# A two-layer decoder trunk on one core: softplus and the first T sums placed right behind the last block of h, and the last mixed result of layer 1 placed ahead of a pair of weight sums

## The chip, the cores and the metric

The kernel runs on one core of one Trainium2 chip. The metric is the device time of one execution in microseconds (us). Five engines of the core take part: TensorE (PE in the profile, with its weight loads as PEld), VectorE (DVE), ScalarE (ACT), GpSimd (POOL) and SyncE (SP, which only issues transfers). Each works through its own list of instructions in the order in which it was written; they meet only at semaphores.

## The reference, cut to what matters

```python
def even_mixer(h, ...):                 # layer 0
    xa, ga, gb_post, gc_pre, v, gb = jnp.split(h @ w_in, EVEN_SPLITS, axis=-1)
    ya = rg_lru(causal_dwconv(xa, conv_w, conv_b), w_a, b_a, w_x, b_x, lam)
    yb = gb_post * causal_dwconv(gc_pre * v, sc_conv_w)
    return jnp.concatenate([ya * silu(ga), yb * silu(gb)], axis=-1) @ w_out

def rg_lru(x, ...):                     # the decay needs softplus(-lam), 1024 numbers
    log_a = -8.0 * r * jax.nn.softplus(-lam)
    ...

def odd_mixer(h, ...):                  # layer 1
    v, g = jnp.split(h @ w_in, 2, axis=-1)
    pooled = ...                        # trailing means over 2, 4, 8, 16 positions, four groups
    mixed = einsum('bsgc,gcd->bsgd', pooled - vg, w_grp) + b_grp
    return (mixed * scale * silu(g)) @ w_out

for layer in range(2):
    h = rmsnorm(x, norm_g[layer]) * (1 + scale) + shift      # shift, scale, gate from c
    x = x + gate * mixer(h)
return rmsnorm(x, final_g)
```

Everything is float32, with 1024 positions and a model width of 1024.

## The kernel before

Each float32 product is made of three passes on PE. An operand is split into an upper part (rounded by ACT, `split_hi` and its like) and the rest (subtracted by DVE, `split_lo` and its like); the passes are upper times upper, upper times lower, lower times upper. PE runs one long written order of matmuls of 128 x 512, and everything else exists to feed it.

**The start of layer 0.** The input h of layer 0 is made in eight blocks of 128 channels. ACT scales a block, ACT rounds it, and DVE subtracts (`low_h`, L1644), which counts the semaphore `h_ready` up by one. PE multiplies each finished block with the weights of head 0's first three projections (xa, gc, v), and after the eighth it goes on with `project(("ga", 0))`, which waits only for the lower part of the ga weights (`split_lo(("ga", 0))`, an L1517 on DVE), then with the gate products r and i, then gbp, then gb. Ahead of gb PE waits for `sga_done`, which DVE's `gate_a(0)` (L1777) gives: the banks of ga must have been read by then.

From head 1 on, projections are made in pairs by Strassen-like sums (`pair`). They need sums and differences of blocks of h, the T sums: T1 and T3 on POOL (`t1_and_t3(kp)`, L918 and L919) and T2 and T4 on DVE (`t2_and_t4(kp)`, L1597 and L1600), for kp = 0 to 3; then their upper parts on ACT and their lower parts on DVE (`low_t`, L1607). POOL starts on kp = 2 only when `low_t(0, 0)` is done, because the buffers of T1 and T3 are used again.

**Softplus** of the 1024 numbers of `lam` lies on DVE as 18 tiny instructions of 128 x 8 (L1688 to L1702), all but the last followed by a wait for itself. It needs an exponential that ACT takes behind the last block of h (`lam_exp`), which itself waits for two tiny DVE instructions (L1680, L1681). Its user is ACT's `decay_tanh(0)`, far behind.

**The turn to the output of layer 1.** PE runs the last four mixing products M0 to M3 of the last group and goes straight into pass A of the output projection. DVE's `mixed(3, m)` (L2135) reads the banks of M0 to M3 and so frees them. Pass A's first step writes eight banks in turn, and the last two of them, for block 3, wait for `mixed(3, 3)`. In the same place DVE also makes sums of the output weights (`t2_and_t4_out`, L2267 and L2271, from POOL's L933 and L935) for the paired products of pass B, and the lower parts of the weights (L1517) and of y (L1584) for each of pass A's eight steps.

Of the kernel before, what the change touches and what calls it, by code (L numbers as in the profile page):

```python
# [13 lines left out]
KB = D // P  # L14
# [106 lines left out]
def build(nc, x, columns, mod_first, mod_second, mod_gate, mod_b, hy_in, gate_w, hy_w_out, pool_in, grp_w,  # L121
# [99 lines left out]
    HI = {unit: n + 1 for n, unit in enumerate(SPLIT)}  # L221
# [21 lines left out]
    with ExitStack() as ctx:  # L243
# [633 lines left out]
        @block.gpsimd  # L877
        def _(pool):
            nc.gpsimd.memset(ident[:, :], 0.0).then_inc(const_step, 1)
            nc.gpsimd.memset(ones[:, :], 1.0).then_inc(const_step, 1)  # L880
            nc.gpsimd.memset(cst[:, 0:1], EPS).then_inc(const_step, 1)
            nc.gpsimd.memset(cst[:, 1:2], TINY).then_inc(const_step, 1)
            nc.gpsimd.iota(pos[:, :], [[1, PAD]], base=1, channel_multiplier=0).then_inc(const_step, 1)
            pool.wait_ge(const_step, 5)
            nc.gpsimd.affine_select(out=ident[:, :], in_=ident[:, :], compare_op=ALU.not_equal, fill=1.0, base=0,
                                    pattern=[[-1, P]], channel_multiplier=1).then_inc(const_step, 1)
            def raw_blocks(q, which):
                return raw[:, raw_at((("R1", "R2")[which], q)), :].rearrange("p (k two n) -> p two k n", two=2, n=P)

            def sums_of_weights(q):  # L890

                first, second = raw_at(("R1", q)), raw_at(("R2", q))
                even, odd = (ssum[:, n, :].rearrange("p (k n) -> p k n", k=KP) for n in range(2))
                a11, a12 = (raw_blocks(q, 0)[:, n, :, :] for n in range(2))
                a21, a22 = (raw_blocks(q, 1)[:, n, :, :] for n in range(2))
                pool.wait_ge(raw_in[second], raw_landed(("R2", q)))
                if q:
                    pool.wait_ge(lo_done, HI["p", q - 1, 4])
                nc.gpsimd.tensor_tensor(even, a21, a22, ALU.add).then_inc(s_ready, 1)  # L899
                pool.wait_ge(raw_in[first], raw_landed(("R1", q)))  # L900
                if q:
                    pool.wait_ge(lo_done, HI["p", q - 1, 5])
                pool.wait_ge(s_ready, 4 * q + 1)
                nc.gpsimd.tensor_tensor(odd, even, a11, ALU.add).then_inc(s_ready, 1)  # L904
                pool.wait_ge(lo_done, HI["p", q, 2])
                pool.wait_ge(s_ready, 4 * q + 2)
                nc.gpsimd.tensor_tensor(even, odd, a12, ALU.add).then_inc(s_ready, 1)  # L907
                pool.wait_ge(lo_done, HI["p", q, 3])
                pool.wait_ge(s_ready, 4 * q + 3)
                nc.gpsimd.tensor_tensor(odd, a21, a11, ALU.add).then_inc(s_ready, 1)  # L910

            def t1_and_t3(kp):

                if kp >= 2:
                    pool.wait_ge(t_lo, 3 * (kp - 1))
                pool.wait_ge(hhi_ready, 2 * kp + 2)
                even, odd = hx(2 * kp), hx(2 * kp + 1)
                nc.gpsimd.tensor_tensor(t_sum(0, kp, 0), even[:, S1], even[:, S2], ALU.subtract).then_inc(t13_added, 1)  # L918
                nc.gpsimd.tensor_tensor(t_sum(0, kp, 2), odd[:, S2], even[:, S2], ALU.subtract).then_inc(t13_added, 1)  # L919

            pool.wait_ge(lo_done, HI["ga", 0])
            for kp in range(KP):
                t1_and_t3(kp)
            for q in range(3 * (HEADS - 1)):
                sums_of_weights(q)

            for q in range(Q["V23", 0], OUT):
                sums_of_weights(q)

            for kp in range(KP):  # L930
                pool.wait_ge(out_in[kp], 32)
                blocks = whole_x[kp]
                nc.gpsimd.tensor_tensor(blocks[:, XOPS["T1"], 1, :], blocks[:, XOPS["B11"], 1, :],  # L933
                                        blocks[:, XOPS["B12"], 1, :], ALU.subtract).then_inc(t13_added, 1)
                nc.gpsimd.tensor_tensor(blocks[:, XOPS["T3"], 1, :], blocks[:, XOPS["B22"], 1, :],  # L935
                                        blocks[:, XOPS["B12"], 1, :], ALU.subtract).then_inc(t13_added, 1)
            for q in range(OUT, len(PAIRS)):
                sums_of_weights(q)
# [566 lines left out]
        def _(dve):  # L1505
# [7 lines left out]
            def split_lo(unit):  # L1513

                at, es = raw_at(unit), E_AT[unit]
                dve.wait_ge(hi_done, HI[unit])
                nc.vector.tensor_tensor(flat(w_lo[:, es:es + 2, :]), raw[:, at, :],  # L1517
                                        flat(w_hi[:, es:es + 2, :]).bitcast(F32), ALU.subtract).then_inc(lo_done, 1)
# [72 lines left out]
            def t2_and_t4(layer, kp):  # L1591

                odd = hx(2 * kp + 1)
                t1, t2, t4 = (t_sum(layer, kp, n) for n in (0, 1, 3))
                at = 2 * (KP * layer + kp)
                dve.wait_ge(t13_added, at + 1)
                nc.vector.scalar_tensor_tensor(out=t2, in0=t1, scalar=-1.0, in1=odd[:, S2], op0=ALU.mult,  # L1597
                                               op1=ALU.subtract).then_inc(t24_added, 1)
                dve.wait_ge(t24_added, at + 1)
                nc.vector.scalar_tensor_tensor(out=t4, in0=t2, scalar=-1.0, in1=odd[:, S1], op0=ALU.mult,  # L1600
                                               op1=ALU.subtract).then_inc(t24_added, 1)
# [82 lines left out]
            def softplus():  # L1684
                e, ratio, square, series, result = (sps[:, n, :] for n in (1, 2, 3, 4, 5))
                terms = 9
                dve.wait_ge(lam_exp, 1)
                step(nc.vector.tensor_scalar(series, e, 2.0, None, ALU.add))  # L1688
                step(nc.vector.reciprocal(ratio, series))
                step(nc.vector.tensor_tensor(ratio, ratio, e, ALU.mult))  # L1690
                step(nc.vector.tensor_tensor(square, ratio, ratio, ALU.mult))
                step(nc.vector.tensor_scalar(series, square, 1.0 / (2 * terms + 1), None, ALU.mult))
                for n in range(terms - 1, 0, -1):
                    step(nc.vector.scalar_tensor_tensor(out=series, in0=series, scalar=1.0 / (2 * n + 1), in1=square,
                                                        op0=ALU.add, op1=ALU.mult))
                step(nc.vector.scalar_tensor_tensor(out=series, in0=series, scalar=1.0, in1=ratio, op0=ALU.add,
                                                    op1=ALU.mult))
                step(nc.vector.tensor_scalar(result, v("lam", 0, HEADS), -1.0, 0.0, ALU.mult, ALU.max))
                step(nc.vector.scalar_tensor_tensor(out=result, in0=series, scalar=2.0, in1=result, op0=ALU.mult,
                                                    op1=ALU.add))  # L1700
                step(nc.vector.tensor_scalar(c8[:, 0, :], result, LRU_C, None, ALU.mult))
                nc.vector.tensor_scalar(c8[:, 1, :], result, -LRU_C, None, ALU.mult).then_inc(softplus_ready, 1)  # L1702
# [31 lines left out]
            def low_g(i):  # L1734
                dve.wait_ge(g_hi_done, i + 1)
                nc.vector.tensor_tensor(g_lo[:, :], raw_g[:, :], g_hi[:, :].bitcast(F32), ALU.subtract)\
                  .then_inc(g_lo_done, 1)
# [86 lines left out]


            low_g(0)
            split_lo(("ga", 0))
            for n in range(3):
                tap(0, n)
# [1 line left out]
            low_xc(0)  # L1831
            gated_v(0)
            split_lo(("gb", 0))
            t2_and_t4(0, 0)
            t2_and_t4(0, 1)
            low_t(0, 0)
            softplus()
            low_t(0, 1)
            for n in range(2):
                short_tap(0, n)  # L1840
# [291 lines left out]
            def mixed(n, m):  # L2132
                dve.wait_ge(*full((f"M{m}", n)))
                dve.wait_ge(gate_done, GB * n + m + 1)
                nc.vector.scalar_tensor_tensor(out=gb_[:, m, :], in0=area((f"M{m}", n)),  # L2135
                                               scalar=v("pool_b", GB * GORDER[n] + m), in1=gb_[:, m, :],
                                               op0=ALU.add, op1=ALU.mult).then_inc(mixed_done, 1)
# [147 lines left out]
            t2_and_t4_out(0)  # L2285
            step_splits(first[1])
            mixed(n, 2)
            t2_and_t4_out(1)
            mixed(n, 3)

            def add_rows(q, which):

# [478 lines left out]
```

## Time and profile before

| what | value |
|---|---|
| median of 3 runs | 1277.48 us (1277.18 to 1278.58) |
| the profiled execution, own time | 1278.88 us |
| its span, first to last instruction | 1276.7 us |
| PE busy | 1256.1 us (98%), 5572 matmuls |
| DVE busy | 976.4 us (76%) |
| ACT busy | 642.5 us (50%) |
| POOL busy | 313.0 us (25%) |
| mean granted TensorE clock | 0.994 of full |

How to read it: PE is busy nearly throughout, so the time is PE's work plus the few places where it stands still. A busy share of 76% on DVE says little by itself; what matters is whether DVE finishes an item before PE comes to it. A matmul's record lasts longer (0.39 us) than the distance to the next one (about 0.23 us), because matmuls are pipelined.

### The profile page before, as it was taken

Reading aid. Unit: us, or ns where it says so; the run is one execution under the profiler, and the core shown is the slowest. Engines: PE = TensorE matmul, PEld = TensorE weight load, DVE = VectorE, ACT = ScalarE, POOL = GpSimd, SP = SyncE. Lnnn points to the kernel's source line nnn. Section 1 sums busy time; section 2 is a strip of 40 time slices with the busy share of each in tenths; the row PEclk is TensorE's granted clock in tenths of the full one; section 3 lists DMA queues with packets and bytes.
Section 4 is the critical chain, followed back from the end, with each engine's and each line's share of the span. In section 5 each row is a group of like instructions: output and inputs, shape, how many; then the busy total and the mean of one; then the engine's idle time right before and its main releaser. Section 6 shows DMA issues by size and latency. Waiting matters only on the chain.

```text
span 1276.7 us, 15259 instructions
## 1 busy us (share of the span) xinstructions
PE 1256.1 (98%) x5572; PEld 1035.2 (81%) x5572; DVE 976.4 (76%) x1146; ACT 642.5 (50%) x905; POOL 313.0 (25%) x182
## 2 busy tenths in 40 slices
PE   6999999999999999999999999999999999999997
PEld 6877888888888888888878888888888888888886
DVE  6799888888878787767577598758748647897677
ACT  8655646464646464545567474243243234443352
POOL 0043444353434433000000023133133131413200
PEclk8999999999999999999999999999999999999999
DMA  8412332312222231598857202321321212882053
GB/s 349 172 47 87 104 112 75 116 71 99 86 100 90 96 137 46 216 382 272 309 169 271 83 17 67 115 83 34 110 74 47 96 70 82 296 281 67 17 182 131
DMA packets 60976, 167.83 MB, mean 131 GB/s; under 512 B 5859, under 2 KB 21347, under 8 KB 60902
## 3 DMA queue, kind: packets, MB, share of 16 engines
q1 hardware_dynamic: 60902, 166.86, 36.6%
q8 instruction: 45, 0.74, 0.2%
q14 instruction: 29, 0.24, 0.1%
HBM read 141.66 MB, written 25.17 MB: 131 GB/s over the span
## 4 chain that ended last, share of the span: by engine, by line
PE 90%; DVE 8%; issue 2%; ACT 1%; DMA 0%; DVEq 0%; SPq 0%; ACTq 0%
PE psum L2360 30%; PE psum L2362 29%; PE psum L2361 29%; DVE w_lo L1517 1%; DVE whole_x L1962 1%; DVE X L1607 1%; PE psum L2507 1%; DVE whole_x L1657 0%; PE psum L2544 0%; DVE bufs L1747 0%; DVE gb_ L2135 0%; DVE w_lo L1539 0%; DVE late L1600 0%; PE psum L2553 0%; DMA whole_x<-in_x 0%
## 5 line engine op out<-in xcount | busy, mean ns | idle before, releaser
L2360 PE MATMUL psum<-X,w_hi 128*128 128x512 f32 x1252 | 489.3, 391 | 5.4 <-DVE X L1644 4.1
L2361 PE MATMUL psum<-X,w_hi 128*128 128x512 f32 x1252 | 488.0, 390 | 0.0
L2362 PE MATMUL psum<-X,w_lo 128*128 128x512 f32 x1252 | 487.9, 390 | 0.0
L2360 PEld LDWEIGHTS psum<-X,w_hi 128*128 128x128 f32 x1252 | 235.6, 188 | 56.7 <-DVE X L1644 4.4
L2361 PEld LDWEIGHTS psum<-X,w_hi 128*128 128x128 f32 x1252 | 235.7, 188 | 49.0 <-issue 0.2
L2362 PEld LDWEIGHTS psum<-X,w_lo 128*128 128x128 f32 x1252 | 235.6, 188 | 48.9
L970 ACT ACTIVATE w_hi<-ssum 128x512 fp32r<-128x512 f32 x156 | 97.1, 626 | 143.2 <-PE psum L2362 111.4
L1517 DVE TENSOR_TENSOR w_lo<-raw,w_hi 128x1024 fp32r<-128x1024 f32 x82 | 102.2, 1247 | 77.4 <-ACT w_hi L948 77.1
L1539 DVE TENSOR_TENSOR w_lo<-ssum,w_hi 128x512 fp32r<-128x512 f32 x156 | 131.2, 849 | 25.6 <-ACT w_hi L970 24.9
L899 POOL TENSOR_TENSOR ssum<-raw 128x512 f32<-128x512 f32 x39 | 71.7, 1838 | 305.7 <-DMA raw<-in_pool_in 245.1
L907 POOL TENSOR_TENSOR ssum<-ssum,raw 128x512 f32<-128x512 f32 x39 | 61.3, 1573 | 346.4 <-DVE w_lo L1539 346.4
L948 ACT ACTIVATE w_hi<-raw 128x1024 fp32r<-128x1024 f32 x82 | 86.4, 1055 | 101.4 <-PE psum L2362 59.3
L910 POOL TENSOR_TENSOR ssum<-raw 128x512 f32<-128x512 f32 x39 | 84.8, 2175 | 83.1 <-DVE w_lo L1539 83.0
L904 POOL TENSOR_TENSOR ssum<-ssum,raw 128x512 f32<-128x512 f32 x39 | 67.6, 1733 | 54.2 <-DVE w_lo L1539 52.0
L1531 DVE TENSOR_TENSOR w_lo<-raw,w_hi 128x1024 fp32r<-128x1024 f32 x39 | 49.1, 1259 | 26.2 <-ACT w_hi L959 26.0
L2360 PE MATMUL psum<-w_hi,y_hi 128*128 128x512 f32 x128 | 49.9, 390 | 0.6 <-DVE gb_ L2135 0.6
L2127 DVE SCALAR_TENSOR_TENSOR gb_<-gb_,vec,win 128x1024 f32<-128x1024 f32 x16 | 20.5, 1283 | 38.3 <-ACT win L1347 38.3
L2361 PE MATMUL psum<-w_lo,y_hi 128*128 128x512 f32 x128 | 49.8, 389 | 0.0
L2362 PE MATMUL psum<-w_hi,y_lo 128*128 128x512 f32 x128 | 49.8, 389 | 0.0
L2360 PE MATMUL psum<-d_hi,w_hi 128*128 128x512 f32 x128 | 49.8, 389 | 0.0
L2361 PE MATMUL psum<-d_lo,w_hi 128*128 128x512 f32 x128 | 49.8, 389 | 0.0
L2362 PE MATMUL psum<-d_hi,w_lo 128*128 128x512 f32 x128 | 49.8, 389 | 0.0
(267 smaller groups left out, 1960.9 us busy)
## 6 DMA issues: line engine op xcount, KB each, us to landing
raw<-in_hy_in SPq DMA_DIRECT2D x48, 512.0 KB, 4.2
raw<-in_hy_w_out SPq DMA_DIRECT2D x48, 512.0 KB, 5.3
raw<-in_pool_in SPq DMA_DIRECT2D x32, 512.0 KB, 4.4
aux<-in_mod_gate SPq DMA_DIRECT2D x16, 512.0 KB, 3.6
y_dram<-bufs SPq DMA_DIRECT2D x16, 512.0 KB, 2.7
raw<-in_mod_second SPq DMA_DIRECT2D x16, 512.0 KB, 5.9
y_dram<-gb_ SPq DMA_DIRECT2D x16, 512.0 KB, 2.9
raw<-in_pool_w_out SPq DMA_DIRECT2D x16, 512.0 KB, 5.9
```

The source lines that it names most:

```text
L899: nc.gpsimd.tensor_tensor(even, a21, a22, ALU.add).then_inc(s_ready, 1)
L904: nc.gpsimd.tensor_tensor(odd, even, a11, ALU.add).then_inc(s_ready, 1)
L907: nc.gpsimd.tensor_tensor(even, odd, a12, ALU.add).then_inc(s_ready, 1)
L910: nc.gpsimd.tensor_tensor(odd, a21, a11, ALU.add).then_inc(s_ready, 1)
L948: nc.scalar.activation(flat(w_hi[:, es:es + 2, :]), raw[:, at, :], ACT.Copy).then_inc(hi_done, 1)
L970: nc.scalar.activation(w_hi[:, es, :], ssum[:, op % 2, :], ACT.Copy).then_inc(hi_done, 1)
L1517: nc.vector.tensor_tensor(flat(w_lo[:, es:es + 2, :]), raw[:, at, :], flat(w_hi[:, es:es + 2, :]).bitcast(F32), ALU.subtract).then_inc(lo_ ...
L1531: ins = nc.vector.tensor_tensor(w_lo[:, es:es + 2, :].rearrange("p two (k n) -> p two k n", k=KP), raw_blocks(q, 0), w_hi[:, es:es + 2, :] ...
L1539: ins = nc.vector.tensor_tensor(w_lo[:, es, :], ssum[:, op % 2, :], w_hi[:, es, :].bitcast(F32), ALU.subtract)
L2360: nc.tensor.matmul(out_, whi, xhi, start=first, stop=False, skip_group_check=check)
L2361: nc.tensor.matmul(out_, whi, xlo, start=False, stop=False, skip_group_check=check)
L2362: return nc.tensor.matmul(out_, wlo, xhi, start=False, stop=last, skip_group_check=check)
```

## The change

```diff
@@ POOL, ahead of the four t1_and_t3(kp) @@
-            pool.wait_ge(lo_done, HI["ga", 0])
+            pool.wait_ge(h_ready, KB)
             for kp in range(KP):
                 t1_and_t3(kp)
@@ DVE, behind the last block of h of layer 0 @@
             low_g(0)
+            softplus()
+            t2_and_t4(0, 0)
             split_lo(("ga", 0))
             for n in range(3):
                 tap(0, n)
...
             low_xc(0)
             gated_v(0)
             split_lo(("gb", 0))
-            t2_and_t4(0, 0)
             t2_and_t4(0, 1)
             low_t(0, 0)
-            softplus()
             low_t(0, 1)
@@ DVE, at the start of pass A of layer 1 @@
             t2_and_t4_out(0)
             step_splits(first[1])
             mixed(n, 2)
+            mixed(n, 3)
             t2_and_t4_out(1)
-            mixed(n, 3)
```

No instruction is added or removed, and no DMA is moved. POOL's four pairs of sums wait for the eighth block of h where they waited for the lower part of the ga weights.

On DVE, at the start of layer 0, the order before reads as follows, from `low_g(0)` (L1736) on; L1517 is `split_lo`, L1747 are the taps of the first convolution, L1597 and L1600 are `t2_and_t4`.

```order
L1736 TENSOR_TENSOR g_lo<-raw_g,g_hi 128x256
L1517 TENSOR_TENSOR w_lo<-raw,w_hi 128x1024
L1747 SCALAR_TENSOR_TENSOR bufs<-psum,vec,bufs 128x1023
L1747 SCALAR_TENSOR_TENSOR bufs<-psum,vec,bufs 128x1022
L1747 SCALAR_TENSOR_TENSOR bufs<-psum,vec,bufs 128x1021
L1517 TENSOR_TENSOR w_lo<-raw,w_hi 128x1024
L1752 TENSOR_TENSOR xc_lo_<-bufs,xc_hi_ 128x1024
```

After the change the same stretch on DVE reads as follows (L1688 to L1702 are softplus).

```order
L1736 TENSOR_TENSOR g_lo<-raw_g,g_hi 128x256
L1688 TENSOR_SCALAR sps<-sps 128x8
L1689 RECIPROCAL sps<-sps 128x8
L1690 TENSOR_TENSOR sps<-sps 128x8
L1691 TENSOR_TENSOR sps<-sps 128x8
L1692 TENSOR_SCALAR sps<-sps 128x8
L1694 SCALAR_TENSOR_TENSOR sps<-sps 128x8 x8
...
L1702 TENSOR_SCALAR c<-sps 128x8
L1597 SCALAR_TENSOR_TENSOR bufs<-bufs,whole_x 128x512
L1600 SCALAR_TENSOR_TENSOR late<-bufs,whole_x 128x512
L1517 TENSOR_TENSOR w_lo<-raw,w_hi 128x1024
```

Eighteen tiny instructions and two of 512 columns now stand between `low_g(0)` and the lower part of the ga weights.

At the start of layer 1's pass A, DVE's order changes like this (L2135 is `mixed`, L2267 and L2271 are `t2_and_t4_out`, L1517 and L1584 the splits of a step).

```order
 L1517 TENSOR_TENSOR w_lo<-raw,w_hi 128x1024
 L1584 TENSOR_TENSOR y_lo<-y_raw,y_hi 128x512
-L2135 SCALAR_TENSOR_TENSOR gb_<-psum,vec,gb_ 128x1024
+L2135 SCALAR_TENSOR_TENSOR gb_<-psum,vec,gb_ 128x1024 x2
 L2267 SCALAR_TENSOR_TENSOR whole_x<-whole_x 128x512
 L2271 SCALAR_TENSOR_TENSOR whole_x<-whole_x 128x512
-L2135 SCALAR_TENSOR_TENSOR gb_<-psum,vec,gb_ 128x1024
 L1517 TENSOR_TENSOR w_lo<-raw,w_hi 128x1024
 L1584 TENSOR_TENSOR y_lo<-y_raw,y_hi 128x512
```

The two `mixed` now stand side by side, and the two sums of the output weights come behind both.

## Rows read from the trace of the kernel before

**Rows 1.** Waits of PE over the span: us in total, times, longest.
```profile
PE psum L2360 <- DVE bufs L1777: 0.9, 1, 0.9
PE psum L2360 <- DVE gb_ L2135: 0.6, 1, 0.6
```

**Rows 2.** DVE timeline from 53 us: start, us, instruction, idle before it and releaser.
```profile
53.87 1.23 DVE L1644 TENSOR_TENSOR X<-whole_x,X 128x1024 fp32r<-128x1024 f32 x1 [1.27 <-ACT X L1078]
...
55.21 0.17 DVE L1681 TENSOR_TENSOR sps<-sps,vec 128x8 f32<-128x8 f32 x1
56.03 0.43 DVE L1736 TENSOR_TENSOR g_lo<-raw_g,g_hi 128x256 fp32r<-128x256 f32 x1 [0.65 <-ACT g_hi L1087]
60.93 1.23 DVE L1517 TENSOR_TENSOR w_lo<-raw,w_hi 128x1024 fp32r<-128x1024 f32 x1 [4.47 <-ACT w_hi L948]
```

**Rows 3.** PE timeline around the first matmul of ga (62.30).
```profile
62.05 0.39 PE L2362 MATMUL psum<-X,w_lo 128*128 128x512 f32 x1
62.30 0.47 PE L2360 MATMUL psum<-X,w_hi 128*128 128x512 f32 x1
```

**Rows 4.** DVE timeline, T sums and softplus where they stood.
```profile
71.56 0.68 DVE L1597 SCALAR_TENSOR_TENSOR bufs<-bufs,whole_x 128x512 f32<-128x512 f32 x1
...
72.88 0.69 DVE L1597 SCALAR_TENSOR_TENSOR bufs<-bufs,whole_x 128x512 f32<-128x512 f32 x1
...
76.45 1.04 DVE L1690 TENSOR_TENSOR sps<-sps 128x8 f32<-128x8 f32 x1
77.53 1.21 DVE L1691 TENSOR_TENSOR sps<-sps 128x8 f32<-128x8 f32 x1
78.77 0.17 DVE L1692 TENSOR_SCALAR sps<-sps 128x8 f32<-128x8 f32 x1
...
81.48 1.29 DVE L1607 TENSOR_TENSOR X<-bufs,X 128x512 fp32r<-128x512 f32 x2
```

**Rows 5.** POOL timeline: the first T sum, and the fifth and sixth.
```profile
62.24 1.30 POOL L918 TENSOR_TENSOR bufs<-whole_x 128x512 f32<-128x512 f32 x1 [60.46 <-DVE w_lo L1517]
...
76.18 1.29 POOL L918 TENSOR_TENSOR bufs<-whole_x 128x512 f32<-128x512 f32 x1 [7.89 <-DVE X L1607]
77.43 1.29 POOL L919 TENSOR_TENSOR aux<-whole_x 128x512 f32<-128x512 f32 x1
```

**Rows 6.** DVE and PE timelines at the first matmul of gb.
```profile
86.72 1.21 DVE L1777 TENSOR_TENSOR bufs<-bufs,psum 128x1024 f32<-128x1024 f32 x1
...
87.98 0.50 PE L2360 MATMUL psum<-X,w_hi 128*128 128x512 f32 x1 [0.94 <-DVE bufs L1777]
```

**Rows 7.** DVE and POOL timelines at the start of pass A of layer 1.
```profile
1105.85 0.68 DVE L2267 SCALAR_TENSOR_TENSOR whole_x<-whole_x 128x512 f32<-128x512 f32 x1
1106.57 1.67 DVE L2271 SCALAR_TENSOR_TENSOR whole_x<-whole_x 128x512 f32<-128x512 f32 x1
1108.15 1.27 DVE L2135 SCALAR_TENSOR_TENSOR gb_<-psum,vec,gb_ 128x1024 f32<-128x1024 f32 x1
...
1105.86 1.82 POOL L933 TENSOR_TENSOR whole_x<-whole_x 128x512 f32<-128x512 f32 x1
```

**Rows 8.** DVE busy in one stretch of pass A, and DVE and PE timelines behind it.
```profile
1109.35:1138.00 28.65, 28.57 (x25) 1.00 0.96 335
...
1137.31 0.68 DVE L1584 TENSOR_TENSOR y_lo<-y_raw,y_hi 128x512 fp32r<-128x512 f32 x1
...
1138.63 0.39 PE L2362 MATMUL psum<-w_hi,y_lo 128*128 128x512 f32 x1
1138.86 0.39 PE L2360 MATMUL psum<-w_hi,y_hi 128*128 128x512 f32 x1
```

**Rows 9.** Stretches: us, busy us (count) of PE, PEld, DVE, ACT, POOL, granted clock, DMA.
```profile
23.00:25.00 2.00, 0.09 (x1) 0.01 (x1) 1.62 (x5) 1.52 (x3) 0.00 (x0) 1.00 1.02 385
25.00:27.10 2.10, 0.00 (x0) 0.00 (x0) 1.21 (x2) 2.10 (x3) 0.00 (x0) 0.52 1.01 390
27.10:32.00 4.90, 4.83 (x12) 3.86 (x13) 4.28 (x5) 2.85 (x3) 0.00 (x0) 0.51 0.60 242
```

## The prediction, made before the changed kernel ran

> **What bounds the kernel now.** The page comes first: PE is busy for 98% of the span, so a change pays only where PE stands still. The list of PE's waits comes next. Behind the start of the kernel it has two entries above half a microsecond: 0.9 us for `gate_a(0)` and 0.6 us for a `mixed` [rows 1]. The change touches both places. Third, the timelines around these two places and around the first matmul of ga, which is where work is put that was not there; and last, the stretches with the granted clock.
>
> The reader is to see one thing above all: at the first matmul of ga there is no wait in the list, and hardly any slack either. The matmul ahead of it starts at 62.05 [rows 3]; ordinary neighbours are 0.23 us apart (1138.63 to 1138.86 [rows 8]), so PE was free for ga at 62.28. The lower part of the ga weights ended at 60.93 + 1.23 = 62.16 [rows 2], and ga started at 62.30. That is a cover of about 0.1 us. DVE's idle time of 4.47 us ahead of that split [rows 2] looks like a free place for 4.5 us of work; it is free for that much and no more.
>
> **The change part by part: softplus and the first T sums.** What is moved into the gap: 18 steps of softplus and one `t2_and_t4`. From L1692 to the instruction behind softplus, 14 steps, it is 81.48 - 78.77 = 2.71 us [rows 4], 0.19 each, so 18 undisturbed steps are 3.5 us. One `t2_and_t4` is 72.88 - 71.56 = 1.32 us [rows 4]. Together 4.8 us. DVE is done with `low_g(0)` at 56.46 [rows 2], so undisturbed the ga split would start at 61.3 where it started at 60.93: 0.35 us later. This is the lower end.
>
> But they will be disturbed. Two of the 18 steps, L1690 and L1691, took 1.04 and 1.21 us and ended at 77.49 and 78.74 [rows 4]; POOL's two sums of that time ended at 77.47 and 78.72 [rows 5]. So a tiny DVE instruction with two SBUF operands stood still until POOL's running sum was over, and POOL's next sum got in between it and the next such step.
>
> The same edit starts POOL earlier. It started 0.08 us behind the event it waited for (62.24 after 62.16), and the eighth `low_h` ends at 53.87 + 1.23 = 55.10 [rows 2], so its first sum now starts at about 55.18. Four sums run 1.25 us apart [rows 5], to about 60.3, or 60.5 with one DVE instruction of 0.3 us between them. This is exactly the time in which softplus is to run. Walking through it, if POOL takes the port first: L1681, due at 55.21, is held to 56.5. ACT's exponential and `g_hi` hang on it, and `low_g(0)` comes 0.65 us behind its end [rows 2], at 57.15; it is held by the second sum to 57.7 and ends at 58.0. L1690 is held by the third sum to 59.25, L1691 by the fourth to 60.5. The other 14 steps take 2.75, to 63.3, `t2_and_t4` 1.3, and the ga split starts at 64.6. If L1681 gets in ahead of POOL: `low_g(0)` is held by the first sum and ends at 56.8, L1690 is held to 58.05, L1691 to 59.3, the first L1694 to 60.55, 12 steps are left (2.3), and the ga split starts at 64.2. So it is 3.3 to 3.7 us late. I take 3.5, and the cover of 0.1 is made up for by the restart: a first matmul behind a wait takes 0.50 us and not 0.39 [rows 6]. **PE loses 3.5 us at ga** (bounds 0.35 and 3.75).
>
> The Trainium skill ("SBUF — State Buffer", section "Who interferes with whom") states a rule against this edit: VectorE with two SBUF inputs and GpSimd reading SBUF take turns on one port pair, and the loser waits for the whole instruction. The two rows above agree. The page adds that a tensor_scalar can contend as well, which no row here shows at 128 x 8; by that, L1688 or L1692 could also be held, which would make the ga split about 0.2 us later and the sum below +2.0 where it is +1.8.
>
> What comes back: at gb PE waits for `gate_a(0)`, which ended at 86.72 + 1.21 = 87.93 [rows 6]. DVE's list ahead of it has the same work in all, about 4.8 us of it now ahead of ga; the lower T parts and the short taps will still take turns with POOL. Even if all of the 3.5 us stayed with DVE, `gate_a(0)` would end no later than 87.93, as the 4.8 us that no longer stand behind ga outweigh them, while PE comes to gb 3.5 us later than before. So this wait goes: 0.94, plus the 0.16 by which a matmul's record outlasts the step to the next (0.39 - 0.23), plus the slow restart of 0.1, **1.2 us back**. Behind it the list of waits has nothing more than 0.2 us at a time; PE is later than before and DVE earlier, so no new wait follows. `decay_tanh(0)` finds softplus done.
>
> **The change part by part: the mixed result.** `mixed(3, 3)` moves to the place where L2267 began, 1105.85, and ends at 1107.1 where it ended at 1109.42 [rows 7]. PE's wait of 0.60 goes, with the same additions: 0.87. Now the two sums of weights are later by 1.2. DVE's work in sum is the same, but POOL runs sums there too (the one of 1105.86 and one more behind it), and L2271 took 1.67 where its like takes 0.69 [rows 4, 7]. By the same turns, L2267 or L2271 ends between 1109.5 and 1109.7 where `mixed` had ended at 1109.42: 0.15 to 0.35 later. What is late next is the lower part of y of pass A's step 7. DVE is busy for 28.57 of the 28.65 us up to it, it ends at 1137.99, and PE needed it at 1138.86 [rows 8]. With PE 0.87 earlier and DVE 0.15 to 0.35 later, the cover of 0.87 is used up and a wait of up to 0.4 us opens. ACT's rounding of the second quarter of the out-weights is 1.2 us later too, but DVE takes it up only behind the splits of two more steps. I take **0.5 us back** (bounds 0.4 and 0.9).
>
> **Sum.** +3.5 - 1.2 - 0.5 = +1.8 us. Against the profiled execution that is 1278.88 + 1.8 = 1280.7; it was 1.4 us above the median of the runs shown, so the predicted median is 1277.48 + 1.8 = **1279.3 us**. For this case alone the bounds of the terms give +1.2 to +2.15, 1278.7 to 1279.6. A measurement of this kernel tells 0.2%, 2.6 us, from no change; this lies within it.
>
> **The rivals.** *A, the forecast.* PE stalls at ga for about 3.5 us and gets 1.7 back. Chance 0.43.
>
> *B, slower: the stall also lowers the clock.* In the longest stop that the profile has, PE did nothing from 23.1 to 27.1; the granted clock was 1.00 for the first two microseconds and 0.52 behind them, and the 12 matmuls behind it ran at 0.51 until 32 (that is 1.2 where 2.4 GHz is full) [rows 9], 0.40 us each and not 0.23, 2.1 us lost. The stop at gb, 0.94 us, lowered nothing. The new stop, with 3.3 us between the end of one matmul and the start of the next, lies between these two and nearer to the long one; against it, PE is fully busy up to the stop here, and had only one-column matmuls ahead of the long one. Price: a third to the whole of the 2.1; I take 1.5. Then +3.3 us, 1280.8 (+2.4 to +4.3). It decides as soon as the clock is lowered for over 2 us of work. The Trainium skill ("TensorE: Matmul & The Clock Gate", section "Part 1: The HAM clock gate") says that the reduced clock is the default and activity releases it, which is on this rival's side. Chance 0.35.
>
> *C, faster by less than can be told: no holding.* Softplus runs undisturbed, because POOL comes later or the port is not what held L1690. Then +0.3 - 1.2 - 0.5 = -1.4 us, 1276.1 (down to -1.8). For it speaks only that two rows are few. Chance 0.15.
>
> The remaining 0.07 is for a term that I don't see, on either side.
>
> **How the numbers follow.** Faster by over 0.2% (below 1274.9) is in none of the three cases; 0.04 for the unseen. Within 0.2%: nearly all of A, all of C, a tenth of B: 0.58. Slower by over 0.2% (above 1280.0): most of B, the upper edge of A and some of the unseen: 0.38. The range goes from C with its full gain, 1275.7, to B with most of its price, 1281.2.
>
> **What the next profile would show.** POOL's first sum at 55.2. L1690 and L1691 at about 1.1 us each, ending with a POOL sum. The ga split at 64 to 65, and in the list of PE's waits a new entry of about 3.3 us for L1517 at the first matmul of ga. The entries for L1777 and L2135 gone; a small one for L1584 near 1138. In the stretch from 66 to 70 the granted clock: 1.00 by A, lower by B. I would be wrong if the ga split started before 62, if POOL's early sums were not held and did not hold, or if PE waited somewhere between 90 and 1100 where it did not before.

## The result, and the profile after

The changed kernel takes 1279.95 us (median of 17 runs, 1278.69 to 1282.63); the kernel before takes 1277.67 us over as many runs (1276.51 to 1279.35). The ratio is 1.0020, with a 95% interval of 1.0013 to 1.0026: slower by 1.7 to 3.3 us, an amount at the edge of the 0.2% that the prediction called no change. The profiled execution took 1280.53 us, with a span of 1278.4 us.

The list of what PE waited for comes first (us in total, times, longest). These are its lines behind the start of the kernel:

```profile
PE psum L2360 <- DVE w_lo L1517: 3.6, 1, 3.6
...
PE psum L2360 <- DVE y_at_r L1584: 0.4, 2, 0.2
```

Both entries of [rows 1] are gone, and one of 3.6 us has come: the first matmul of ga waits for the lower part of its weights. The DVE timeline shows how that part came to be late (start, us, instruction; compare [rows 2, 4]):

```profile
55.25 1.28 DVE L1681 TENSOR_TENSOR sps<-sps,vec 128x8 f32<-128x8 f32 x1
57.18 0.85 DVE L1736 TENSOR_TENSOR g_lo<-raw_g,g_hi 128x256 fp32r<-128x256 f32 x1 [0.65 <-ACT g_hi L1087]
57.96 1.25 DVE L1688 TENSOR_SCALAR sps<-sps 128x8 f32<-128x8 f32 x1
59.24 0.20 DVE L1689 RECIPROCAL sps<-sps 128x8 f32<-128x8 f32 x1
59.48 0.97 DVE L1690 TENSOR_TENSOR sps<-sps 128x8 f32<-128x8 f32 x1
60.49 0.17 DVE L1691 TENSOR_TENSOR sps<-sps 128x8 f32<-128x8 f32 x1
...
64.72 1.22 DVE L1517 TENSOR_TENSOR w_lo<-raw,w_hi 128x1024 fp32r<-128x1024 f32 x1
```

And the POOL timeline of the same stretch:

```profile
55.22 1.29 POOL L918 TENSOR_TENSOR bufs<-whole_x 128x512 f32<-128x512 f32 x1 [53.44 <-DVE X L1644]
56.46 1.29 POOL L919 TENSOR_TENSOR aux<-whole_x 128x512 f32<-128x512 f32 x1
57.71 1.46 POOL L918 TENSOR_TENSOR bufs<-whole_x 128x512 f32<-128x512 f32 x1
59.15 1.29 POOL L919 TENSOR_TENSOR aux<-whole_x 128x512 f32<-128x512 f32 x1
```

The two lists are to be read against each other. L1681 works on eight columns and took 0.17 us before; now it ends at 56.53, as POOL's first sum ends at 56.51. L1736 ends at 58.03, 0.28 behind the second sum; L1688 ends at 59.21, where the third ends at 59.17; L1690 at 60.45, where the fourth ends at 60.44. One DVE instruction is held by each POOL sum. L1689, a reciprocal of one operand, ran for its 0.20 us inside the fourth sum and was not held; the first step behind the four sums, L1691, takes 0.17 again. The fourteen steps from L1692 on and `t2_and_t4` run undisturbed, and the ga split starts at 64.72 where it started at 60.93.

PE's timeline at ga, the stop and what follows it, and then the last matmul ahead of gb and the first of gb (compare [rows 3, 6]):

```profile
62.10 0.39 PE L2362 MATMUL psum<-X,w_lo 128*128 128x512 f32 x1
66.08 0.76 PE L2360 MATMUL psum<-X,w_hi 128*128 128x512 f32 x1 [3.60 <-DVE w_lo L1517]
...
69.53 0.40 PE L2362 MATMUL psum<-X,w_lo 128*128 128x512 f32 x1
...
91.99 0.39 PE L2362 MATMUL psum<-X,w_lo 128*128 128x512 f32 x1
92.22 0.39 PE L2360 MATMUL psum<-X,w_hi 128*128 128x512 f32 x1
```

And the stretches (us, then busy us and count of PE, PEld, DVE, ACT, POOL, then the granted clock and DMA):

```profile
63.00:66.00 3.00, 0.00 (x0) 0.00 (x0) 2.90 (x7) 0.90 (x1) 0.00 (x0) 1.00 0.00 0
66.00:68.00 2.00, 1.92 (x5) 1.56 (x6) 1.96 (x2) 0.00 (x0) 0.00 (x0) 0.50 0.39 57
68.00:70.00 2.00, 2.00 (x8) 1.57 (x7) 1.97 (x3) 0.20 (x1) 0.00 (x0) 0.65 0.50 205
70.00:72.00 2.00, 2.00 (x10) 1.68 (x9) 2.00 (x2) 2.00 (x3) 0.00 (x0) 1.00 0.10 16
```

The start of ga lies 3.98 us behind its neighbour, where it was 0.25: 3.7 us lost. Then the clock is 1.2 and not 2.4 GHz until about 69.4. The ninth matmul of ga starts 3.45 us behind the first; eight steps of 0.23 are 1.8, so another 1.6 us is lost. At gb PE goes on in its usual step of 0.23: the stop of 0.94 us is gone.

At the end of pass A the other end of the change shows, in DVE's and PE's timelines (compare [rows 8]):

```profile
1139.59 0.68 DVE L1584 TENSOR_TENSOR y_lo<-y_raw,y_hi 128x512 fp32r<-128x512 f32 x1
...
1139.91 0.39 PE L2362 MATMUL psum<-w_hi,y_lo 128*128 128x512 f32 x1
1140.41 0.47 PE L2360 MATMUL psum<-w_hi,y_hi 128*128 128x512 f32 x1
```

The lower part of y of step 7 ends at 1140.27, and PE, which could have started at 1140.14, starts at 1140.41. The list of waits does not name this one; with the slow restart it costs about 0.4 us.

Both kernels run the same 5572 matmuls in the same order, so the start of each can be set against the start of the same one before. This is what the profiled execution of the changed kernel lost (+) or gained (-) from place to place, in us, beside the terms of the forecast:

| place | measured | forecast |
|---|---|---|
| the stop at ga | +3.7 | +3.5 |
| lowered clock behind it | +1.6 | 0 |
| gb | -1.2 | -1.2 |
| head 1 (100 to 133 us before) | -1.3 | 0 |
| small places from there to 1080 us | -0.6 | 0 |
| block 3 of pass A (L2135) | -0.9 | -0.9 |
| step 7 of pass A | +0.4 | +0.4 |
| sum | +1.7 | +1.8 |

It is one execution of each; the medians lie 2.3 us apart. What was gained in head 1 are three small waits of the profile before. The list of waits has two of them, and the third follows at 130.10:

```profile
110.19 0.47 PE L2360 MATMUL psum<-X,w_hi 128*128 128x512 f32 x1 [0.15 <-ACT bufs L994]
118.90 0.47 PE L2360 MATMUL psum<-X,w_hi 128*128 128x512 f32 x1 [0.23 <-DVE bufs L1568]
```

### The profile page after: what moved, and what is told of

The parts are those of the page before. It is cut to its first block, busy times and chain, and to the rows that moved or that the text cites. A ratio compares the mean times of both kernels' runs of the same rounds, so it can differ in the third digit from the quotient of the medians.

```text
span 1278.4 us, 15259 instructions
## 1 busy us (share of the span) xinstructions
PE 1256.1 (98%) x5572; PEld 1036.5 (81%) x5572; DVE 977.0 (76%) x1146; ACT 643.2 (50%) x905; POOL 312.7 (24%) x182
## 4 chain that ended last, share of the span: by engine, by line
PE 92%; DVE 5%; ACT 1%; issue 1%; DMA 0%; DVEq 0%; SPq 0%; ACTq 0%
PE psum L2360 30%; PE psum L2361 30%; PE psum L2362 30%; DVE whole_x L1962 1%; DVE whole_x L1628 1%; PE psum L2507 1%; DVE X L1644 1%; DVE w_lo L1517 0%; DVE late L1628 0%; DVE whole_x L1657 0%; PE psum L2544 0%; ACT w_hi L948 0%; DMA whole_x<-in_x 0%; ACT whole_x L1075 0%; PE psum L2553 0%
## 5 line engine op out<-in xcount | busy, mean ns | idle before, releaser
L1517 DVE TENSOR_TENSOR w_lo<-raw,w_hi 128x1024 fp32r<-128x1024 f32 x82 | 105.5, 1287 | 71.2 <-ACT w_hi L948 71.0
L1531 DVE TENSOR_TENSOR w_lo<-raw,w_hi 128x1024 fp32r<-128x1024 f32 x39 | 48.7, 1248 | 26.2 <-ACT w_hi L959 25.9
```

What stands on the lines that cost most here:

```text
L1531: ins = nc.vector.tensor_tensor(w_lo[:, es:es + 2, :].rearrange("p two (k n) -> p two k n", k=KP), raw_blocks(q, 0), w_hi[:, es:es + 2, :] ...
```

## The experiments

All ratios are against the kernel before on the same chip, with a 95% interval. 1 us is 0.0008.

**The two parts apart.** The first run puts only `mixed(3, 3)` ahead:

```diff
             mixed(n, 2)
+            mixed(n, 3)
             t2_and_t4_out(1)
-            mixed(n, 3)
```

> Only mixed(3,3) is put ahead of the second pair of out-weight sums; the start of layer 0 is as before. By the theory that the wait at block 3 goes and the cover at step 7 is used up: the PE wait for L2135 (0.60 us) is gone, a wait of 0.2 to 0.4 us for L1584 opens near 1138, and the time is 0.4 to 0.7 us less than before. By the rival that nothing is late next: 0.87 us less and no gap near 1138. No change in the granted clock.

Measured: 1277.14 us, ratio 1.0002 (0.9991 to 1.0012). The expected gain of 0.4 to 0.7 us cannot be told from nothing by the times. In the profile the wait for L2135 is gone, and no gap opened at step 7, so the rival read the profile better; but the wait was not always there to be won: in the profiles of three kernels in which `mixed(3, 3)` stands where it stood before (the next two, and the one with POOL alone early) the list of waits has no L2135 either. Here is the list of the next one, whole but for the start:

```profile
PE psum L2360 <- DVE w_lo L1517: 3.6, 1, 3.6
...
PE psum L2360 <- DVE y_at_r L1584: 1.1, 4, 0.4
```

That run has only the part at the start of layer 0:

```diff
-            pool.wait_ge(lo_done, HI["ga", 0])
+            pool.wait_ge(h_ready, KB)
...
             low_g(0)
+            softplus()
+            t2_and_t4(0, 0)
             split_lo(("ga", 0))
```

> Only the part at the start of layer 0 (POOL's early wait, softplus and the first T2 and T4 ahead of the ga weights); mixed(3,3) stands as before. By the theory that the stall at ga and the clock behind it are the loss: PE waits 3.6 us at the first matmul of ga, the clock falls to half for some 3 us behind it, the wait for L1777 is gone, and the time is 2.5 to 4 us more than before, more than the whole change costs. By the rival that the loss comes from the end part: no more than 1 us from before.

Measured: 1280.99 us, ratio 1.0026 (1.0016 to 1.0037), 2.0 to 4.7 us above before. The stall is 3.6 us, and the clock is 0.50 from 64.5 to 67 and 0.85 from 67 to 69:

```profile
64.50:67.00 2.50, 2.42 (x6) 1.97 (x7) 2.43 (x3) 0.00 (x0) 0.00 (x0) 0.50 0.53 162
```

The whole loss lies in this part. This kernel has the old order at pass A, and yet PE stands at step 7 as in the whole change, 0.3 us beyond its step of 0.23:

```profile
1139.21 0.39 PE L2362 MATMUL psum<-w_hi,y_lo 128*128 128x512 f32 x1
1139.73 0.47 PE L2360 MATMUL psum<-w_hi,y_hi 128*128 128x512 f32 x1
```

**Softplus without POOL.** Only softplus moves; POOL waits for the ga weights as before, and `t2_and_t4(0, 0)` stays.

```diff
             low_g(0)
+            softplus()
             split_lo(("ga", 0))
...
             low_t(0, 0)
-            softplus()
             low_t(0, 1)
```

> Only softplus is moved ahead of the ga weights; POOL waits as before for them, and T2 and T4 stay where they were. By the theory that POOL's sums hold softplus: with POOL still asleep the 18 steps take 3.6 us, from 56.4 to 60.0, fit into DVE's idle 4.47 us, and the ga split starts at 60.9 as before; no stall at ga, full clock, the wait for L1777 gone: 1.2 us less than before, up to 2.5 us less if the small stalls of head 1 go as well. By the rival that the moved DVE work is too long by itself, or that two small-operand steps take over 1 us without POOL: the split starts at 61.5 or later and PE stalls for over 0.5 us.

Measured: 1274.76 us, ratio 0.9985 (0.9973 to 0.9996), 0.5 to 3.4 us under before. DVE's timeline:

```profile
54.80 0.17 DVE L1681 TENSOR_TENSOR sps<-sps,vec 128x8 f32<-128x8 f32 x1
55.62 0.43 DVE L1736 TENSOR_TENSOR g_lo<-raw_g,g_hi 128x256 fp32r<-128x256 f32 x1 [0.66 <-ACT g_hi L1087]
55.97 0.17 DVE L1688 TENSOR_SCALAR sps<-sps 128x8 f32<-128x8 f32 x1
...
56.40 0.17 DVE L1690 TENSOR_TENSOR sps<-sps 128x8 f32<-128x8 f32 x1
...
59.43 0.17 DVE L1702 TENSOR_SCALAR c<-sps 128x8 f32<-128x8 f32 x1
60.52 1.23 DVE L1517 TENSOR_TENSOR w_lo<-raw,w_hi 128x1024 fp32r<-128x1024 f32 x1 [0.92 <-ACT w_hi L948]
```

The 18 steps take 3.6 us (55.97 to 59.60) without POOL, and 0.92 us of DVE's idle time is left. Neither L1517 nor L1777 is in this kernel's list of waits. So the gap was large enough for softplus; it was not for softplus held by POOL with a `t2_and_t4` behind it.

**Softplus and the mixed result.** The two edits of the first and the third run together.

```diff
             low_g(0)
+            softplus()
             split_lo(("ga", 0))
...
             mixed(n, 2)
+            mixed(n, 3)
             t2_and_t4_out(1)
-            mixed(n, 3)
```

> Softplus alone ahead of the ga weights, POOL's wait and T2 and T4 as before, and mixed(3,3) ahead of the second pair of out-weight sums. If both gains stand side by side: the sum of the two runs that make one edit each, 1.6 to 3.2 us less than before, faster than both kernels. If the gains hide each other, no better than softplus alone.

Measured: 1275.03 us, ratio 0.9983 (0.9972 to 0.9995). Faster than both kernels, and no different from softplus alone; its list of waits has a line of its own at step 7:

```profile
PE psum L2360 <- DVE y_lo L1584: 0.5, 1, 0.5
```

**POOL early alone.** DVE's order is that of before; only POOL's wait is the new one.

```diff
-            pool.wait_ge(lo_done, HI["ga", 0])
+            pool.wait_ge(h_ready, KB)
```

> Only POOL's wait is changed to the eighth block of h; DVE's order is as before, softplus where it stood. By the theory that POOL's turns with DVE set the times: the tiny L1681 is held to 56.5 and low_g to 58.0, but the ga split still starts at 60.9 because DVE had idle time, so no stall at ga; the subtraction for xc_lo behind it is no longer held (1.1 us less), and the wait for L1777 shrinks or goes: 0.5 to 1.2 us less than before. By the rival that an early POOL is itself what costs PE: a stall at ga of over 1 us and a time above before.

Measured: 1277.07 us, ratio 0.9990 (0.9982 to 0.9999), 0.1 to 2.3 us under before. L1681 takes 1.28 us and `low_g` 0.86, as in the whole change, but DVE still has idle time ahead of the ga split. L1777 is gone from the list of waits here too. `xc_lo` is no longer held; the last row is the one of the kernel before, beside a POOL sum of 66.01 to 68.29:

```profile
59.55 1.23 DVE L1517 TENSOR_TENSOR w_lo<-raw,w_hi 128x1024 fp32r<-128x1024 f32 x1 [2.97 <-ACT w_hi L948]
...
65.73 1.23 DVE L1752 TENSOR_TENSOR xc_lo_<-bufs,xc_hi_ 128x1024 fp32r<-128x1024 f32 x1
...
67.11 2.26 DVE L1752 TENSOR_TENSOR xc_lo_<-bufs,xc_hi_ 128x1024 fp32r<-128x1024 f32 x1
```

An early POOL cost PE nothing here, where DVE had room.

**Two early sums and not four.** The whole change, but POOL goes on waiting after its first pair.

```diff
             pool.wait_ge(h_ready, KB)
-            for kp in range(KP):
+            t1_and_t3(0)
+            pool.wait_ge(lo_done, HI["ga", 0])
+            for kp in range(1, KP):
                 t1_and_t3(kp)
```

> The whole change, but POOL makes only the first pair of T1 and T3 early and waits for the ga weights with the other three pairs. By the theory that each early POOL sum holds one DVE step: low_g is done at 58.0 and softplus runs undisturbed, the ga split starts at 62.8 where it started at 64.7, PE stalls 1.8 us at ga and not 3.6; if a shorter stop leaves the clock at full, the time is within 0.5 us of before; if the clock falls all the same, 1.5 to 2 us above before. By the rival that the amount of moved work alone sets the stall: 3.6 us as in the whole change.

Measured: 1276.57 us, ratio 0.9987 (0.9976 to 0.9997): 0.4 to 3.1 us under before, where at most 0.5 us to either side was expected. The list of waits, a row of DVE's timeline and a stretch (this file's lines are two further on, so that L1690 is the L1688 of the others):

```profile
PE psum L2362 <- DVE w_lo L1519: 1.7, 1, 1.7
...
56.61 0.16 DVE L1690 TENSOR_SCALAR sps<-sps 128x8 f32<-128x8 f32 x1
...
64.00:67.00 3.00, 3.00 (x15) 2.47 (x14) 2.96 (x3) 0.44 (x1) 1.33 (x2) 1.00 0.44 161
```

The same DVE order, with two POOL sums fewer, stalls PE for 1.7 us and not for 3.6: the moved work costs 1.7 with the first two sums, the other two sums cost 1.9. The tensor_scalar that the third sum held for 1.25 us takes 0.16 where no sum runs. The clock stayed at full from 60 to 70. The moved work with no early sum at all was not run, so the forecast's lower bound of 0.35 us stays an estimate.

**PE kept at work while it waits.** The whole change, with matmuls whose results nobody reads.

```diff
             pe.wait_ge(modv0_ready, 2 * DIRECT)
+            for n in range(14):
+                nc.tensor.matmul(area(("ga", 0), HALVES[0]), h_half(0, 0, 0)[:, 0:P], h_half(1, 0, 0), start=True, stop=True,
+                                 skip_group_check=True)
             project(("ga", 0))
```

> The whole change, with 14 extra matmuls of 128 x 512 ahead of the first one of ga, whose results nobody reads (they go to a bank that ga overwrites), so that PE works while it waits. By the theory that the stop lowers the clock in most runs: the stall stays at 3.6 us from the last useful matmul to the first of ga, the granted clock behind it stays at full, and the time is 1 to 1.7 us less than that of the whole change. By the rival that the clock falls seldom or its price is small: equal to the whole change within 0.5 us.

> The whole change once more, beside the three others on the same chip. 2 to 2.6 us above before as in its first timing; in the profile a stall of 3.6 us at ga, and the clock at half for about 3 us behind it if the stop lowers it each time, at full if that was chance.

Measured, on the same chip and in turns: with the 14 matmuls 1278.17 us, ratio 1.0003 (0.9994 to 1.0012); the whole change without them 1281.22 us, ratio 1.0026 (1.0016 to 1.0035). The ga weights come no earlier in the first; 14 useless matmuls make it 3.0 us faster by the medians, where 1 to 1.7 us were expected. The stretches of the first:

```profile
63.00:65.00 2.00, 1.65 (x8) 1.03 (x6) 1.97 (x4) 0.00 (x0) 0.00 (x0) 1.00 0.00 0
65.00:67.00 2.00, 2.00 (x9) 1.63 (x10) 1.97 (x2) 0.00 (x0) 0.00 (x0) 1.00 0.40 133
67.00:69.00 2.00, 2.00 (x10) 1.67 (x9) 1.96 (x3) 0.19 (x1) 0.00 (x0) 1.00 0.32 129
```

And those of the second:

```profile
61.00:65.00 4.00, 0.38 (x2) 0.21 (x2) 3.77 (x10) 1.61 (x2) 0.00 (x0) 0.89 0.00 0
65.00:67.00 2.00, 2.00 (x5) 1.61 (x6) 1.96 (x2) 0.00 (x0) 0.00 (x0) 0.50 0.61 160
67.00:69.00 2.00, 2.00 (x6) 1.52 (x5) 1.96 (x3) 0.47 (x1) 0.00 (x0) 0.50 0.25 102
69.00:71.00 2.00, 2.00 (x6) 1.52 (x6) 2.00 (x3) 2.00 (x4) 0.00 (x0) 0.52 0.31 41
```

And PE's timeline of the second, its first matmul of ga and the fifteenth:

```profile
64.82 0.77 PE L2360 MATMUL psum<-X,w_hi 128*128 128x512 f32 x1 [3.62 <-DVE w_lo L1517]
...
70.93 0.41 PE L2362 MATMUL psum<-X,w_lo 128*128 128x512 f32 x1
```

Full clock throughout in the one, half clock until 71 in the other. In all three profiles with the stop of 3.6 us the clock fell, for stretches of different length: in this second one 14 steps take 6.11 us and not 3.2, so 2.9 us are lost, where the first lost 1.6 and the run with the start alone 1.5. The mean granted clock is on record for every run: 0.991 to 0.993 in nine of the ten of the whole change and 0.994 in the tenth, 0.994 to 0.996 in the eleven with the 14 matmuls, and 0.994 to 0.996 in 30 of the 32 of the kernel before on that chip. So the clock very likely fell in nearly all of the ten runs.

**A stop in between.** Five useless matmuls and not 14.

```diff
-            for n in range(14):
+            for n in range(5):
```

> As the run with 14 extra matmuls ahead of ga, but with 5, so that PE stands still for about 2.5 us between the last of them and the first of ga (3.6 us without them, 0.4 with 14; 1.7 in the run with the first pair alone, where the clock stayed at full). If a stop of 2.5 us already lowers the clock: half clock behind the stop and a time like that of the whole change, 2 to 3 us above before. If not: full clock and a time like that with 14, within 0.5 us of before.

Measured: 1279.52 us, ratio 1.0021 (1.0011 to 1.0032), with runs from 1277.40 to 1284.71. The profile shows a stop of 2.41 us and full clock behind it, and it is of the shortest execution of the twelve (a row of PE's timeline, then a stretch):

```profile
64.78 0.50 PE L2360 MATMUL psum<-X,w_hi 128*128 128x512 f32 x1 [2.41 <-DVE w_lo L1517]
...
64.50:67.00 2.50, 2.22 (x10) 1.81 (x11) 2.46 (x3) 0.00 (x0) 0.00 (x0) 1.00 0.41 103
```

Six of the twelve lie under 1279, six over 1280. The mean granted clock of the five longest, from 1280.88 up, is 0.990 to 0.993; in the other seven it is 0.995 or 0.996, and in the 17 runs of the kernel before on that chip never under 0.994. So after a stop of 2.4 us the clock probably fell in five runs of twelve. No profile of one of the five was taken, so that it fell at this place is not shown.

## Why the prediction was right, and where it was not

The time of 1279.95 lies in the range, and the change was forecast as a small loss within 0.2%; it is a loss of about 0.2%. Point by point:

- **No cover at ga: right.** PE had 0.1 us, and the ga split, put at 64.2 to 64.6, started at 64.72. The loss of 3.5 us measured 3.7.
- **POOL's sums hold the tiny steps: right, and shown.** Case C, no holding, is refuted by the rows above. The runs show the cause: without POOL the 18 steps take 3.6 us and fit the gap, and with two sums fewer and the same DVE order the stop is 1.9 us shorter. Of the two walks it was the one with POOL first, with one difference: the third sum held L1688, a tensor_scalar, and not L1690. The Trainium skill ("SBUF — State Buffer", section "Who interferes with whom") had said that tensor_scalar can contend; the row of 1.25 us agrees, and that of 0.16 us in the run with two early sums shows the same step where no sum runs.
- **The wait at gb comes back: right.** L1777 is gone from the list, in the whole change and with softplus alone, and PE gets 1.2 us back there, as forecast. Softplus alone is 0.5 to 3.4 us faster than before; in its profile gb gives 1.2 of that and head 1 another 1.3.
- **The mixed result: wrong.** "I take 0.5 us back" rested on a wait that was in one profile. The edit alone measures 1.0002, the two together no better than softplus alone, and three profiles with the old order show no such wait. DVE's list ahead of `mixed(3, 3)` is held by POOL's out-weight sums more or less from profile to profile: the six instructions between the second `mixed` and the third take 9.5 us in the profile before and 8.0 to 8.2 us in those three. That the table's two last terms agree with the forecast is therefore luck. The wait at step 7 that was foreseen is in four profiles of seven with the new order (the whole change twice, 0.4 and 0.6 us with the slow restart; softplus with the mixed result, 0.7; two early sums, 0.4) and also in one of four with the old order (the start alone, 0.4), so that the edit opens it is not shown.
- **The clock: the wrong case was called likelier.** Case A, full clock behind the stop, had 0.43; case B 0.35. The clock fell in each of three profiles, and the price of 1.5 us that B put on it measured 1.5, 1.6 and 2.9. B's time of 1280.8 still lies above the measured median of 1279.95. (Its lower bound of +2.4 does not follow in the way of its upper one, 2.15 + 2.1: from 1.2 and a third of 2.1 it would be +1.9. Nothing else rests on it.)
- **Head 1: a return that the sum put at nothing.** "Nothing more than 0.2 us at a time" was read from the list as nothing to be had there. The three small waits of head 1 with their slow restarts cost 1.3 us in the profile before. They are in neither of the profiles of the whole change, nor in any of the six others with softplus ahead of the ga weights. Of the two other runs with softplus in its old place, the one with POOL alone early has all three (1.2 us), the one with the mixed edit alone has lost all but 0.2 us of them. So part of this return may be chance.

So the time came out nearly right by luck: a clock price of 1.5 to 2.9 us was left out, and returns of about as much were left out too, in head 1 and in small places behind it. With the clock held at full by useless matmuls the change measures 0.5 us above before by the medians (0.8 under to 1.5 above), where case A said +1.8; the 1.3 us of head 1 would account for the difference, which is not shown for the medians. How much of head 1's return belongs to the change is not settled.

## What to carry to other kernels

Idle time on an engine is a place for work of that length at that engine's own pace; ask what else will run then, and above all whether the edit itself moves something into the same time, as POOL's early wait did here. Softplus alone fitted (0.9985); with POOL's four sums beside it and 1.3 us more of DVE's work it stalled PE for 3.6 us. A wait that stands in one profile is not yet a gain: look for it in a second one before a term is made of it. And where PE must stand still for microseconds at full clock, the stop may cost more than its length: here 3.6 us of stop cost another 1.5 to 2.9 us in clock.

## What the hardware did that was not expected

Behind a stop of 3.6 us between full streams of matmuls the granted clock was 0.50 in three profiles of three; behind one of 1.7 us and one of 2.4 us it was 1.00 in one profile each, though the mean clock of five runs of twelve suggests that it fell in them with the stop of 2.4. Keeping PE at work over the stop with 14 matmuls whose results are thrown away was worth 3.0 us.

A tiny tensor_scalar of 128 x 8, with one SBUF operand, was held by a POOL sum just as the two-operand steps were (1.25 us for 0.17); a reciprocal of the same size was not (0.20 us inside the next sum).
